# The first expert stage of a two-block kernel: every second panel from the 32nd as split fp32r products, and the weight stream of both expert stages in half panels

## The chip, the cores and the metric

The kernel runs on one core of one Trainium2 chip. The metric is the device time of one execution in microseconds; the median of three runs before the change is 3483.83 (3479.95 to 3484.11).

## What is computed

The reference runs 256 tokens of width 2048 through two blocks. The first (three mixers and a gated feed-forward layer) and the first half of the second (pooling and attention) are not touched by the change. What matters is the second block's expert layer, where each token has 8 x 16 of 16384 experts:

```python
def peer(xn, w_pq, sub_k1, sub_k2, expert_u, expert_v):
    ...
    eidx = e1 * PEER_NKEYS + e2
    gates = jax.nn.softmax(vs, axis=-1).astype(xn.dtype)
    ...
    def block(args):
        xb, ib, gb = args
        act = jax.nn.gelu(jnp.einsum('tkd,td->tk', expert_u[ib], xb))
        return jnp.einsum('tk,tkd->td', act * gb, expert_v[ib])
```

Everything is float32. After the layer a gated projection ends the block.

## The kernel before

All weights come as one stream of panels of 128 x 2048 float32 (1 MB). SyncE (SP) brings them into `ring`, a buffer of two panels, in four quarter transfers of 128 x 512 each. A panel is used in one of two ways. A *plain* panel is multiplied as it lies, in float32. A *split* panel is first divided: ScalarE copies each quarter, rounded, to `whi` (type fp32r; line 504), VectorE or GpSimd (POOL) subtracts that from the quarter into `wlo` (lines 517, 2271), and TensorE adds up the products of the upper and lower parts with those of x. There is one `whi` and one `wlo`: an upper quarter of the next split panel waits until TensorE has used the same quarter of the last one.

The expert layer has two stages. **The first** (`eu`, 128 panels, all plain) computes the activations of all 16384 experts for 192 of the 256 tokens (`TD`): `project_plain` makes 16 products of 192 columns a panel (line 761), into four PSUM banks in turn, and ScalarE takes each result through gelu into `A` (`expert`). **The second** (`ev`, 128 panels, all split, `accumulate_experts`) multiplies A by the gates, divides it too, and adds up the output in eight PSUM banks; VectorE makes all lower parts there (line 2271), the gate products, the lower parts of A's tiles and the own values below.

The other 64 tokens are not multiplied by all experts. Each has its 128 experts fetched: 64 gathers of 128 rows for u (`gather_u`, line 3088) and 64 for v (`gather_v`, line 3095), issued by POOL, two tokens' halves at a time. For each gather of u VectorE makes a dot product of the 128 rows with x in token-major form, `xtm` (line 2237), which ScalarE had copied from PSUM to the buffer `parked`. For each gather of v it makes two weighted additions (line 1464, the own-value halves).

The gates of the 192 tokens are scattered by POOL into a table in DRAM: 192 indirect transfers (line 3107), each of 128 elements, which start when VectorE has finished the routing (`pk_et`), while the first stage runs. After every third scatter POOL issues one gather of u. Gather k of u has one of four buffers (`u_rows`) and waits until dot k-4 is done (`own_step`). When all scatters have landed, POOL loads the gate table in pieces of four panels.

Each engine works through its own list in the order in which the program writes it, and semaphores hold it where it must wait. So what stands in a list behind an instruction that waits, waits too. SP refills a quarter of the ring when the plain panel there has used it (`quarter_used`, `panel_done`) or the split panel there has both its parts (`w_lo_pool`, `w_lo_dve`):

```python
                if split == 2:
                    for q in range(4):
                        if q < 3:
                            sp.wait_ge(quarter_used, turn(i, 6, 3 * quarter_index(n - 2) + q + 1))
                        else:
                            sp.wait_ge(panel_done, turn(i, 2, n - 1))
                        fill(n, q, i)
                    return
```

## Time and profile before

| | |
|---|---|
| median of three runs | 3483.83 us |
| the profiled execution's own time | 3480.06 us |
| its span, first to last instruction | 3478.4 us |
| granted TensorE clock, mean | 0.995 |
| TensorE / VectorE / ScalarE / POOL busy | 98% / 65% / 41% / 44% |
| moved from and to HBM | 798 MB, 229 GB/s over the span |
| first expert stage, first to last product | 2049.0 to 2718.6 us |
| second expert stage, first to last product | 2722.9 to 3354.9 us |

The profile is of one execution. Its share of busy time is an average over many stages; TensorE's ends are modelled, so two products in a row overlap in the rows, and what one costs is read from where the next begins. A DMA share of 1 means that the packets of all queues together took the time of all 16 engines.

### The profile page before, as it was taken

To read this page: it belongs to the slowest core of one execution; us is meant where nothing else is said; L and a number is where in the kernel's file an instruction comes from. 1 tells how busy PE (TensorE), PEld (TensorE's weight loads), DVE (VectorE), ACT (ScalarE), POOL (GpSimd) and SP (SyncE) were. 2 spreads that over 40 slices of the span, in tenths; PEclk is the share of its full clock that TensorE was granted. 3 is DMA by queue.
4 is the path that set the end of the run, shared out by engine and by line. 5 is a ranking of instruction groups with operands and counts; after the bars stand their busy time and mean duration, and the time that the engine had idled before them with its cause. 6 is when DMAs were issued, how large, how long until landed. Compare 5 with 4: busy or idle time off the path is not lost.

```text
span 3478.4 us, 67437 instructions
## 1 busy us (share of the span) xinstructions
PE 3398.6 (98%) x20692; PEld 3071.4 (88%) x20692; DVE 2266.4 (65%) x3642; ACT 1425.6 (41%) x2544; POOL 1528.0 (44%) x1085
## 2 busy tenths in 40 slices
PE   8999999999999999999999999999999899999999
PEld 6889998999888888888979999999999777777789
DVE  6779864755788888334745669322222688889885
ACT  1245455645544444556534420110000355555554
POOL 0027674555544444444515410688888211111114
PEclk9999999999999999999999999999999999999999
DMA  5444444565566665565433656999999999999965
GB/s 177 140 161 154 154 160 137 180 204 182 194 222 224 220 208 185 189 192 167 159 120 134 197 167 202 289 335 337 328 332 328 356 346 340 332 343 338 353 223 170
DMA packets 395926, 798.22 MB, mean 229 GB/s; under 512 B 68800, under 2 KB 68928, under 8 KB 378912
## 3 DMA queue, kind: packets, MB, share of 16 engines
q1 hardware_dynamic: 344304, 630.46, 54.6%
q0 software_dynamic: 51504, 166.19, 14.0%
q8 instruction: 73, 1.20, 0.1%
q14 instruction: 45, 0.37, 0.0%
HBM read 779.60 MB, written 16.88 MB: 229 GB/s over the span
## 4 chain that ended last, share of the span: by engine, by line
PE 44%; DVE 19%; POOL 13%; issue 10%; DMA 9%; ACT 2%; DVEq 2%; SPq 0%; ACTq 0%; POOLq 0%
POOL gates L3107 10%; DMA ring<-stream 8%; PE ps L728 7%; PE ps L721 7%; PE ps L725 7%; PE ps L688 5%; DVE arena L1464 3%; PE ps L838 2%; PE ps L842 2%; PE ps L839 2%; DVE wlo L517 2%; DVE wlo L2271 2%; DVE arena L1458 2%; DVE ps L1882 2%; DVE arena L1461 1%
## 5 line engine op out<-in xcount | busy, mean ns | idle before, releaser
L504 ACT ACTIVATE whi<-ring 128x512 fp32r<-128x512 f32 x1696 | 1037.0, 628 | 941.6 <-PE ps L728 284.1
L517 POOL TENSOR_TENSOR wlo<-ring,whi 128x512 fp32r<-128x512 f32 x458 | 611.9, 1338 | 731.4 <-ACT whi L504 730.6
L517 DVE TENSOR_TENSOR wlo<-ring,whi 128x512 fp32r<-128x512 f32 x448 | 425.0, 967 | 379.7 <-ACT whi L504 355.2
L761 PE MATMUL ps<-arena,ring 128*128 128x192 f32 x4096 | 666.0, 326 | 0.0
L761 PEld LDWEIGHTS ps<-arena,ring 128*128 128x128 f32 x4096 | 665.5, 190 | 0.2 <-issue 0.2
L3107 POOL DMA_INDIRECT gates<-arena x192 | 351.9, 1833 | 213.4 <-DVE arena L2230 155.2
L2378 ACT ACTIVATE arena<-ps 128x256 f32<-128x256 f32 (+5 forms) x307 | 116.6, 380 | 749.6 <-PE ps L761 564.1
L2271 DVE TENSOR_TENSOR wlo<-ring,whi 128x512 fp32r<-128x512 f32 x508 | 339.7, 688 | 72.9 <-ACT whi L504 57.6
L742 PE MATMUL ps<-xhl,whi 128*128 128x512 f32 x1408 | 384.5, 394 | 0.0
L721 PE MATMUL ps<-xhl,whi 128*128 128x256 f32 x1856 | 305.5, 287 | 2.3 <-ACT xhl L578 1.4
L728 PE MATMUL ps<-xhl,wlo 128*128 128x256 f32 x1856 | 299.9, 284 | 4.6 <-POOL wlo L525 2.1
L725 PE MATMUL ps<-xhl,whi 128*128 128x256 f32 x1856 | 301.0, 284 | 1.6 <-DVE xhl L584 1.4
L3095 POOL DMA_INDIRECT arena<-stream,arena x64 | 68.9, 1077 | 514.9 <-DVE parked L1464 505.6
L742 PEld LDWEIGHTS ps<-xhl,whi 128*128 128x128 f32 x1408 | 240.7, 189 | 32.3
L721 PEld LDWEIGHTS ps<-xhl,whi 128*128 128x128 f32 x1856 | 257.8, 192 | 5.3 <-ACT xhl L578 2.1
L728 PEld LDWEIGHTS ps<-xhl,wlo 128*128 128x128 f32 x1856 | 256.7, 192 | 6.2 <-POOL wlo L525 2.8
L725 PEld LDWEIGHTS ps<-xhl,whi 128*128 128x128 f32 x1856 | 257.4, 192 | 3.0 <-DVE xhl L584 2.9
L746 PEld LDWEIGHTS ps<-xhl,wlo 128*128 128x128 f32 x1408 | 215.9, 189 | 32.3 <-DVE wlo L517 2.5
L1458 DVE TENSOR_TENSOR arena<-arena 128x192 f32 (+11 forms) x361 | 234.7, 663 | 12.2 <-ACT arena L2378 5.1
L525 POOL TENSOR_TENSOR wlo<-ring,whi 128x512 fp32r<-128x512 f32 x132 | 180.2, 1387 | 126.5 <-ACT whi L504 125.3
L867 PE MATMUL ps<-whi,pair_tiles 128*128 128x512 f32 x508 | 205.1, 404 | 25.8 <-ACT whi L504 25.6
L746 PE MATMUL ps<-xhl,wlo 128*128 128x256 f32 x1408 | 224.2, 281 | 1.6 <-DVE wlo L517 1.6
(297 smaller groups left out, 5516.8 us busy)
## 6 DMA issues: line engine op xcount, KB each, us to landing
ring<-stream SPq DMA_DIRECT2D x2380, 256.0 KB, 4.0
gates<-arena POOLq DMA_DIRECT2D x16, 768.0 KB, 4.6
arena<-gates POOLq DMA_DIRECT2D x32, 384.0 KB, 9.1
gates<-arena POOLq DMA_INDIRECT x192, 6.2
res<-xT SPq DMA_DIRECT2D x4, 512.0 KB, 7.6
res<-xT POOLq DMA_DIRECT2D x1, 2048.0 KB, 11.0
outT<-res POOLq DMA_DIRECT2D x1, 2048.0 KB, 9.6
parked<-outT POOLq DMA_DIRECT2D x1, 2048.0 KB, 13.5
```

The source lines that it names most:

```text
L504: act.activation(quarters(whi, g), quarters(ring[:, n % SLOTS, :], g), ACT.Copy).then_inc(w_hi, 1)
L517: eng.tensor_tensor(quarters(wlo, g), quarters(ring[:, n % SLOTS, :], g), quarters(whi, g).bitcast(F32), ALU.subtract).then_inc(done, 1)
L721: pe.matmul(out, block(whi, k), hi[k], start=(k == 0), stop=False)
L725: pe.matmul(out, block(whi, k), lo[k], start=False, stop=False)
L728: mm = pe.matmul(out, block(wlo, k), hi[k], start=False, stop=(k == KD - 1))
L742: pe.matmul(ps[:, p % 4, :], block(whi, k), xhl[:, :, k * T:(k + 1) * T], start=(k == 0), stop=False, skip_group_check=True)
L746: mm = pe.matmul(ps[:, p % 4, 0:T], block(wlo, k), xhi[:, k * T:(k + 1) * T], start=False, stop=(k == KD - 1), skip_group_check=True)
L761: mm = pe.matmul(ps[:, p % 4, 0:TD], slot(n, k), nxe[:, k * T:k * T + TD], start=(k == 0), stop=(k == KD - 1))
L867: pe.matmul(ps[:, g, :], hi, whi[:, w], start=first, stop=False)
L1458: return dve.tensor_tensor(out, a, b, op)
L2271: dve.tensor_tensor(quarters(wlo, g), quarters(ring[:, n % SLOTS, :], g), quarters(whi, g).bitcast(F32), ALU.subtract).then_inc((w_lo_pool ...
L3107: pool.indirect_dma_start(gates, bass.IndirectOffsetOnAxis(ap=place[:, c:c + 1], axis=0), weight[:, c:c + 1], None, compute_op=ALU.add).th ...
```

## The change

In the first stage panels 0 to 31 stay plain. From panel 32 on the even panels are split and the odd ones plain. A split panel's upper quarters meet both parts of x in one product of 384 columns (`split_x`, two runs of 192), the lower quarters meet the upper part of x (192 columns); the bank then holds two sums of 192 columns, which VectorE adds into `A` (`add_parts`) before ScalarE's gelu. ScalarE and POOL make the two parts of x once, after the first two panels. VectorE's list now has, for each pair of panels, the four lower quarters, the sum of the pair before, and one or two of the 64 dots. The dots read x from the PSUM banks 4 to 7, where TensorE put it, and the copy to `parked` is gone. `u_rows` has three buffers, so that gather k waits for dot k-3. From the third panel of the first stage to the end of the second, SP moves a panel in two transfers of 128 x 1024, each when both its quarters are free.

```diff
+PLAIN = 32
...
-                  ("eu", NK), ("ev", NK), ("pp", 2), ("pg", 16)):
+                  ("eu", PLAIN), ("mixed", NK - PLAIN), ("ev", NK), ("pp", 2), ("pg", 16)):
...
-            u_high = [parked[:, 4096 + D * k:4096 + D * (k + 1)] for k in range(2)]
+            sums = [parked[:, 1024 * (h + 1):1024 * (h + 2)] for h in range(2)]
+            u_high = parked[:, 6144:6144 + D]
...
-        u_rows = [*spare, *u_high]
+        nxd = nxe.rearrange("p (k t) -> p k t", t=T)[:, :, 0:TD]
+        u_rows = [*spare, u_high]
...
+                if moves_in_halves(n):
+                    for q in (0, 2) if quarter is None else (quarter - 1,):
+                        part = slice(q * QUARTER, (q + 2) * QUARTER)
+                        sp.dma_start(ring[:, n % SLOTS, part], src[:, part]).then_inc(landed[4 * (n % SLOTS) + q], 16)
+                    return
...
-                if split == 2:
-                    for q in range(4):
-                        if q < 3:
+                if split != 1 or moves_in_halves(n):
+                    for q in (1, 3) if moves_in_halves(n) else range(4):
+                        if is_split(n - 2):
+                            per = 4 if split == 1 else 2
+                            for k in range(q // 2 * 2, q + 1) if moves_in_halves(n) else (q,):
+                                sp.wait_ge((w_lo_pool, w_lo_dve)[k % 2], turn(i, per, 2 * split_index(n - 2) + k // 2 + 1))
+                        elif q < 3:
...
+            def project_halved(j, i=None):
+
+                n, p = PANELS["eu"] + j, OUT["eu"] + j
+                pe.wait_ge(evac_done, turn(i, 4, p - 3))
+                for g in range(4):
+                    upper_ready(n, g, i, 2)
+                    for k in range(4 * g, 4 * g + 4):
+                        pe.matmul(ps[:, p % 4, 0:2 * TD], block(whi, k), split_x[:, :, k * TD:(k + 1) * TD], start=(k == 0), stop=False,
+                                  skip_group_check=True)
+                    quarter_ready(n, g, i, 2)
+                    for k in range(4 * g, 4 * g + 4):
+                        mm = pe.matmul(ps[:, p % 4, 0:TD], block(wlo, k), split_x[:, 0, k * TD:(k + 1) * TD], start=False, stop=(k == KD - 1),
+                                       skip_group_check=True)
+                    mm.then_inc(quarter_used if g < 3 else panel_done, 1)
...
-            with pe.Fori(0, NK // 4 - 1) as i:
+            with pe.Fori(0, PLAIN // 4 - 1) as i:
                 for j in range(4, 8):
                     project_plain(j, i)
...
+            with pe.Fori(0, (NK - PLAIN) // 4) as i:
+                for j in range(PLAIN, PLAIN + 4, 2):
+                    project_halved(j, i)
+                    project_plain(j + 1, i)
...
-            for k in range(STEPS):
-                rows = u_rows[k % 4]
-                dve.wait_ge(row_in[k % 4], row_before[k % 4] + 16 * (k // 4 + 1))
-                tell("own_step", dve.tensor_tensor_reduce(rows, rows, xtm, 1.0, 0.0, ALU.mult, ALU.add, own_act[:, k:k + 1]))
+            xtm = ps[:, 4:8, :].rearrange("p b n -> p (b n)")
...
+            def add_parts(j):
+
+                dve.wait_ge(panel_done, PANELS["eu"] + j + 1)
+                dve.wait_ge(evac_done, OUT["eu"] + j)
+                out = ps[:, (OUT["eu"] + j) % 4, :]
+                dve.tensor_reduce(A[:, j * TD:(j + 1) * TD], out[:, 0:2 * TD].rearrange("p (a t) -> p t a", t=TD), AX.X, ALU.add) \
+                    .then_inc(evac_done, 1)
+
+            for m in range(turns):
+                rests_all(dve, PANELS["mixed"] + 2 * m)
+                if m:
+                    add_parts(PLAIN + 2 * m - 2)
+                for k in range(min(STEPS, m * 3 // 2), min(STEPS, (m + 1) * 3 // 2)):
+                    own_dot(k)
...
+            def panel_ahead(j, i=None):
+
+                for g in range(4):
+                    high_quarter(act, PANELS["eu"] + j, g, i, 4, PANELS["eu"] + j - 2)
+                (expert_added if j > PLAIN or i is not None else expert)(j - 2, i)
+                expert(j - 1, i)
...
-                if k >= 4:
-                    pool.wait_ge(S["own_step"], k - 3)
+                b = k % len(u_rows)
+                if k >= len(u_rows):
+                    pool.wait_ge(S["own_step"], k - len(u_rows) + 1)
```

How VectorE's list changes where the routing ends and the dots begin. Names: `ISA ... 128x2048` is a dot and the `128x1` behind it reads its sum. Before:

```order
L2227 COPY arena<-arena 128x128
L2208 COPY arena<-arena 64x64 x4
L2230 COPY arena<-con 128x1
L2237 ISA arena<-arena,parked 128x2048
L2237 ISA arena 128x1
L2237 ISA arena<-arena,parked 128x2048
L2237 ISA arena 128x1
L2237 ISA parked,arena<-parked 128x2048
```

and now:

```order
L2275 COPY arena<-con 128x1
L540 TENSOR_TENSOR wlo<-ring,whi 128x512 x4
L2284 ISA arena<-arena,ps 128x2048
L2284 ISA arena 128x1
L540 TENSOR_TENSOR wlo<-ring,whi 128x512 x4
L2294 TENSOR_REDUCE arena<-ps 128x192
L2284 ISA arena<-arena,ps 128x2048
L2284 ISA arena 128x1
L2284 ISA parked,arena<-parked,ps 128x2048
L2284 ISA arena 128x1
L540 TENSOR_TENSOR wlo<-ring,whi 128x512 x4
L2294 TENSOR_REDUCE arena<-ps 128x192
```

The dots stood in one row of 64; now four lower quarters stand ahead of each one or two of them, and each group of lower quarters stands behind the dots before it.

ScalarE's list at the same place, after the routing's exponential; line 2378 before is 2442 now (gelu of a panel), and 519 copies an upper quarter. Before:

```order
L2378 ACT_TABLE_LOAD
L2378 ACTIVATE arena<-arena 128x256
L2898 UNCONDITIONAL_BRANCH
L2898 ISA
L2378 ISA
L2378 ACT_TABLE_LOAD
L2378 ACTIVATE arena<-ps 128x192
```

and now, where the split panels begin:

```order
L2442 ACTIVATE arena<-ps 128x192 x2
L519 ACTIVATE whi<-ring 128x512 x4
L2442 ACTIVATE arena<-ps 128x192 x2
L519 ACTIVATE whi<-ring 128x512 x4
L2442 ACTIVATE arena<-arena 128x192
L2442 ACTIVATE arena<-ps 128x192
```

Where one gelu followed another, the four upper quarters of the next split panel now stand ahead of the two gelus of the pair before.

## Rows read from the trace of the kernel before

**Rows 1.** The page's headline.
```profile
span 3478.4 us, 67437 instructions
```
**Rows 2.** The page, the chain that ended last, by line.
```profile
POOL gates L3107 10%; DMA ring<-stream 8%; PE ps L728 7%; PE ps L721 7%; PE ps L725 7%; PE ps L688 5%; DVE arena L1464 3%; PE ps L838 2%; PE ps L842 2%; PE ps L839 2%; DVE wlo L517 2%; DVE wlo L2271 2%; DVE arena L1458 2%; DVE ps L1882 2%; DVE arena L1461 1%
```
**Rows 3.** Stretches: us, busy (x instructions) PE, PEld, DVE, ACT, POOL, clock, DMA share, GB/s.
```profile
2215.00:2718.70 503.70, 503.64 (x3100) 503.35 (x3098) 142.72 (x124) 37.87 (x100) 420.66 (x246) 1.00 1.03 331
2718.70:2760.00 41.30, 31.90 (x122) 24.74 (x123) 29.93 (x56) 17.73 (x36) 7.16 (x8) 0.92 0.97 370
2760.00:3354.00 594.00, 572.50 (x2436) 443.33 (x2435) 530.22 (x974) 320.31 (x610) 80.97 (x88) 1.00 0.94 339
```
**Rows 4.** Line 761: count, ns min/median/max, first to last start (two passes each).
```profile
L761 PE MATMUL ps<-arena,ring x4096: 326/326/430, 2049.0 to 2718.3; 128*128 128x192 f32 x196
```
**Rows 5.** Timeline of PE in the up stage: start, us, engine, line.
```profile
900.86 1.08 PE L742 MATMUL ps<-xhl,whi 128*128 128x512 f32 x4
901.78 0.64 PE L746 MATMUL ps<-xhl,wlo 128*128 128x256 f32 x4
902.26 0.63 PE L742 MATMUL ps<-xhl,whi 128*128 128x512 f32 x2
```
**Rows 6.** Timeline of PE after the second expert stage.
```profile
3355.43 0.28 PE L891 MATMUL ps<-con,arena 128*128 128x128 f32 x1
...
3355.94 0.28 PE L891 MATMUL ps<-con,arena 128*128 128x128 f32 x1
```
**Rows 7.** Lines 3107 (scatters, with waits) and 3088 (half of the u gathers).
```profile
L3107 POOL DMA_INDIRECT gates<-arena x192: 1541/1547/3508, 2190.2 to 2703.7; - x192
...
  issue: 58.2, 191
...
L3088 POOL DMA_INDIRECT parked<-expert_rows,arena x32: 998/998/2998, 2211.5 to 2705.5; - x32
...
DMA to landing us min/median/max: 7.0/8.3/10.6
```
**Rows 8.** Timeline, a dot and the scatter behind its start.
```profile
2203.81 2.29 DVE L2237 CUSTOM_DVE_ANT_0 arena<-arena,parked 128x2048 f32<-128x2048 f32 x1 [13.88 <-DMA arena<-expert_rows,arena]
...
2204.10 3.44 POOL L3107 DMA_INDIRECT gates<-arena  x1 [0.30 <-issue]
```
**Rows 9.** Line 2237, the dots.
```profile
L2237 DVE DVE_READ_ACCUMULATOR2_ANT arena<- x64: 76/82/86, 2206.0 to 2718.5; 128x1 f32 x64
L2237 DVE CUSTOM_DVE_ANT_0 arena<-arena,parked x32: 2291/2292/2293, 2203.8 to 2697.8; 128x2048 f32<-128x2048 f32 x32
```
**Rows 10.** Groups from 2760 to 3354 (busy us, mean ns | idle before); last: line 3095.
```profile
L2271 DVE TENSOR_TENSOR wlo<-ring,whi 128x512 fp32r<-128x512 f32 x487 | 325.6, 688 | 63.7 <-ACT whi L504 49.1
L504 ACT ACTIVATE whi<-ring 128x512 fp32r<-128x512 f32 x487 | 287.1, 624 | 180.3 <-DMA ring<-stream 158.2 <-PE ps L872 17.5
...
L1464 DVE SCALAR_TENSOR_TENSOR parked<-arena,parked 128x1024 f32<-128x1024 f32 x123 | 157.3, 1279 | 0.0
...
L3095 POOL DMA_INDIRECT arena<-stream,arena x64: 939/1142/1435, 2718.8 to 3319.1; - x64
```
**Rows 11.** DMA queues and ring issues, 2760 to 3354; last: 2055 to 2185.
```profile
DMA packets 81356, 201.07 MB, mean 339 GB/s; under 512 B 9257, under 2 KB 9257, under 8 KB 73928
...
q1 hardware_dynamic: 70598, 128.55, 62.4%
q0 software_dynamic: 10755, 72.50, 31.8%
...
ring<-stream SPq DMA_DIRECT2D x488, 256.0 KB, 7.2
...
ring<-stream SPq DMA_DIRECT2D x97, 256.0 KB, 3.6
```
**Rows 12.** Timeline of PE where the second expert stage begins.
```profile
2722.90 0.77 PE L867 MATMUL ps<-whi,first_ev 128*128 128x512 f32 x1 [4.25 <-ACT whi L504]
...
2729.14 0.39 PE L867 MATMUL ps<-whi,pair_tiles 128*128 128x512 f32 x1
```

More of the change, by code:

```diff
@@ L86, in _runs @@
     for a, b in zip(names, names[1:]):
-        first, end, split = PANELS[a], NPANELS if b is None else PANELS[b], 1 if a in SPLIT else 2 if a == "eu" else 0
+        first, end, split = PANELS[a], NPANELS if b is None else PANELS[b], 1 if a in SPLIT else {"eu": 2, "mixed": 3}.get(a, 0)
         if runs and runs[-1][2] == split:
@@ L109, in split_index @@
 def split_index(n):
-    return sum(min(n, end) - first for first, end, split in RUNS if split == 1 and first < n)
+    return sum(min(n, end) - first if split == 1 else (min(n, end) - first + 1) // 2
+               for first, end, split in RUNS if split in (1, 3) and first < n)
 def quarter_index(n):
-    return split_index(n) + min(max(n - PANELS["eu"], 0), NK)
+    return sum(min(n, end) - first for first, end, split in RUNS if split and first < n)
 def is_split(n):
-    return any(split == 1 and first <= n < end for first, end, split in RUNS)
+    return any(first <= n < end and (split == 1 or split == 3 and (n - first) % 2 == 0) for first, end, split in RUNS)
 def split_before(n):
@@ L462, in two_blocks_kernel @@
         row_in, row_before = (zeroed_row0, x_back_row1, pos_row2, parked_row3), (256, 16, 16, 16)
+        u_before_v = [16 * len(range(k, STEPS, len(u_rows))) if k < len(u_rows) else 0 for k in range(4)]
         scattered = [sem(f"scattered{b}") for b in range(2)]
@@ L490, in turn, with moves_in_halves, high_quarter @@
             return v if i is None else i * per + v
+        def moves_in_halves(n):
+            return PANELS["eu"] + SLOTS <= n < PANELS["pg"]
         def wait_landed(eng, n, q, i=None, per=0):
-            eng.wait_ge(landed[4 * (n % SLOTS) + q], turn(i, 16 * per // SLOTS, 16 * (n // SLOTS + 1)))
-        def high_quarter(act, n, g, i=None, per=0):
-            before = split_before(n)
+            count = 16 * (n // SLOTS + 1)
+            if moves_in_halves(n):
+                q -= q % 2
+            elif q % 2 and n >= PANELS["pg"]:
+                count -= 16 * ((PANELS["pg"] - PANELS["eu"]) // SLOTS - 1)
+            eng.wait_ge(landed[4 * (n % SLOTS) + q], turn(i, 16 * per // SLOTS, count))
+        def high_quarter(act, n, g, i=None, per=0, before=None):
+            before = split_before(n) if before is None else before
             wait_landed(act, n, g, i, per)
@@ L880, in accumulate_experts, with turn_sums @@
                     one(k, end=(k == NK - 1))
-            def turn_sums(r, rows, own=None):
+            def turn_sums(r, rows, own=False):
                 for g in range(4):
@@ L889, in turn_sums @@
                         bank, at = ps[:, pair_bank(m // 2), :], m % 2 * T
-                        for b in range(2 if own is None else 1):
+                        for b in range(1 if own else 2):
                             mm = pe.transpose(bank[:, at + b * P:at + (b + 1) * P], rows[:, b * D + m * P:b * D + (m + 1) * P], ident)
-                        if own is not None:
+                        if own:
                             pe.matmul(bank[:, at + P:at + TD], rows[:, D + m * P:D + (m + 1) * P], halves, start=True, stop=True,
                                       skip_group_check=True)
-                            mm = pe.matmul(bank[:, at + TD:at + T], own[:, m * P:(m + 1) * P], halves, start=True, stop=True,
+                            mm = pe.matmul(bank[:, at + TD:at + T], sums[m // 8][:, m % 8 * P:(m % 8 + 1) * P], halves, start=True, stop=True,
                                            skip_group_check=True)
@@ L2282, in _ @@
             dve.wait_ge(evac_done, OUT["eu"] + NK)
+            for h in range(2):
+                tell("own_step", dve.memset(sums[h], 0.0))
             with dve.Fori(0, NK // 8 - 1) as i:
@@ L3096, in gather_v @@
                     .then_inc(row_in[k % 4], 16)
+            for q in range(4):
+                c = slice(4 * q * TD, 4 * (q + 1) * TD)
+                hi, lo = (split_x[:, part, c].rearrange("p (k t) -> p k t", t=TD) for part in range(2))
+                pool.wait_ge(x_hi, XQ["eu"] + q + 1)
+                pool.tensor_tensor(lo, nxd[:, 4 * q:4 * q + 4, :], hi.bitcast(F32), ALU.subtract).then_inc((x_lo_pool, x_lo_dve)[q % 2], 1)
             pool.wait_ge(S["pk_et"], 1)
```

72 lines of the change are left out of this document (47 added, 25 removed).

## The prediction

> **What bounds the kernel now.** The span is 3478.4 us [rows 1]; the two expert stages fill it from 2049 to 3355. First the chain that ended last: its largest share is not TensorE but POOL's scatter, line 3107, with 10%, then ring transfers with 8% [rows 2]. So I read the stretches before any duration. In the first expert stage TensorE never rests, but from 2215 on the DMA share is 1.03, and POOL is busy for 421 of 504 us [rows 3]. The stage runs from 2049.0 to 2718.6 [rows 4], 669.6 us for 128 panels, 5.23 each. POOL's stream of 192 scatters and 64 gathers starts at 2190.2 and its last gather starts at 2705.5 and takes 3.0 [rows 7]: it ends at 2708.5, ten us before the last product. The two are level today, and a shorter TensorE is worth only what POOL, and the rows that POOL fetches, let through.
>
> In the second expert stage (2760 to 3354) TensorE is modelled as busy for 572.5 of 594 us, DVE for 530, and the DMA share is 0.94 [rows 3]. The 122 panels there (487 upper quarters, four to a panel [rows 10]) take 4.87 us each. ScalarE sat idle there for 158 us until a ring transfer had landed [rows 10]. That stage hangs on landings.
>
> **The change, part by part.** *Products.* A split panel has 16 products of 384 columns and 16 of 192 in fp32r. In the up stage four products of 512 take 0.92 us (900.86 to 901.78) and four of 256 take 0.48 [rows 5]: 230 and 120 ns. Between them 384 columns are 175 ns. A 192-column product in fp32r stands nowhere. The line through 120 and 230 gives 92; but in the tail one transpose and four passes of 64 columns take 0.51 us together (3355.43 to 3355.94 [rows 6]): 102 ns each, with fresh weights, however few the columns. The other end is the f32 price of the same columns, 327 ns (5.23/16). It is nearest to the neighbour in its own type, 256 columns, so I take 117. A split panel is then 16 x (175 + 117) = 4.67 us, a pair 4.67 + 5.23 = 9.90 instead of 10.46, and 48 pairs give 27 us on TensorE alone: the stage would end at 2216.4 + 48 x 9.90 = 2691.6. At 327 ns a pair is 13.3 us and the stage ends at 2853.
>
> *VectorE.* It now does 192 subtractions of 0.69 us [rows 10], 48 sums of the two runs (from PSUM, no longer than a subtraction) and the 64 dots of 2.29 + 0.08 us [rows 9]: 4 x 0.69 + 0.69 + 1.5 x 2.37 = 7.0 us in a pair of 9.9. There is room. But the order counts: the dots of pair m stand ahead of the subtractions of pair m+1, and TensorE can't begin split panel m+1 without these. The dots, three in two pairs, run out in the 43rd of 48 pairs. Thus five pairs, 49.5 us, are always left after the last dot: **for the stage to end at 2718.6 as now, the last dot must be over by 2668.4** (0.7 us for the first quarter's subtraction between them). Today dots lie on no one's path but POOL's.
>
> *POOL.* Bare, its stream is 192 x 1.547 + 64 x 0.998 + 255 x 0.304 between instructions = 438.4 us [rows 7]; measured, it took 518.3. The other 79.9 us are the dots: a scatter that began at 2204.10, 0.3 us into a dot of 2.29, took 3.44 us and not 1.55 [rows 8]; it goes on where the dot ends. The dots now take x from PSUM, with one operand in SBUF. No row shows such an operation beside a POOL issue, so the 79.9 us lie between gone and kept. I take them as gone: on my reading the two engines meet at SBUF, and one of the dot's operands leaves it. In their place come 192 subtractions with both operands in SBUF: between 0 and their whole 192 x 0.69 = 132 us. The nearest row is the second stage, where such work fills 530 of 594 us and POOL's gathers have a median of 1.142 us instead of 0.998 [rows 3, 7, 10]: 0.144 each at 0.89 of the time. In the new stage the subtractions fill 2.76 of some 10.6 us, so 256 x 0.144 x 0.26/0.89 = 11 us.
>
> The Trainium skill (SBUF — State Buffer, "Who interferes with whom") says that a VectorE instruction with at most one SBUF input does not contend with GpSimd, while one with two contends with GpSimd's reads, and the second to issue is blocked fully until the first ends. The blocking agrees with the stretched scatter. By it the dots would give back all of their 79.9 us, and the subtractions could take up to 132: it speaks for one half of this change and against the other.
>
> *Three row buffers instead of four.* Gather k waits for dot k-3. At the start gather 3 waits for dot 0, which now stands behind the subtractions of panel 32, whose quarters land at about 2216: some 5 us of stall, once. Later a row has three gathers' time (some 21 us) for landing, 8.3 us [rows 7], and dot: hidden, and if that cover goes the rival below is its price.
>
> *The sum of this stage.* POOL ends at 2190.2 + 5 + 438.4 + 11 = 2644.6; its last gather lands 8.3 us after its start, at 2651.9; dot and subtraction end at 2655.0; five pairs later it is 2704.5. TensorE alone: 2691.6. The DMA engines: 1.03 x 503.7 = 519 us of work, less 19 by the larger transfers (next part), 500, at the same share 485 us: 2700. Three bounds within 13 us of each other disturb one another, so I add 4.5 to the latest: 2709, **9.6 us less**.
>
> *Half-panel transfers.* From 2760 to 3354 the ring's queue moved 128.55 MB in 70598 packets in 62.4% of 16 engines' time, the other queue 72.50 MB in 10755 in 31.8% [rows 11]. With a price per packet and one per byte these two equations give 11 ns and 0.040 ns: estimates. The 9257 packets under 512 B are 16 for each of the 576 transfers of all kinds in the stretch; so a panel has 512 data packets (128 rows by four quarters) and 64 small ones, and in halves 256 and 32. The 288 saved are 288 x 11/16 = 0.20 us of 3.02 per panel: 25 us over the second stage if the DMA sets its pace alone, 19 over 96 panels of the first. Against it: a half's refill goes out after the second quarter's subtraction, not the first's. In the second stage that is one own-value half and one subtraction later, 1.28 + 0.69 us [rows 10], for the first half, and about half as much for the second: 1.5 us in a loop of two panels, 96 us over 128 panels if a landing took as long as now. But landings take 7.2 us there and 3.6 with the ring alone [rows 11]; half of it is queue, and with less in flight it shrinks. Ends: -25 and +96. I keep the gain and charge a sixth of the loss, 16: **8 us less**.
>
> *Between the stages.* TensorE idles 4.25 us before 2722.90, and its first panel takes to 2729.14, 6.2 us where 4.53 is usual, at a lower clock (0.92 granted in that stretch [rows 3, 12]). Now the first panel's parts are made ahead, and the last dot is long over; the last gelu, tile copy and subtraction remain, some 2 us: **4 us less**.
>
> Nothing else is on the path: ScalarE's four upper copies of 0.62 us a pair stand where it waited for TensorE; the four copies of x before and the eight part operations now lie under plain panels, before 2190.
>
> Sum: 3480.06 - 9.6 - 4 - 8 = 3458.5 against the profiled execution, which lies 3.8 under the median of the runs; so **3462** for the median.
>
> **The rivals.** *Rows late (slower).* The mechanism: POOL's stream stays long, dots wait for rows, the subtractions behind them wait, TensorE waits. It decides where POOL loses more than 25 us to VectorE and the DMA (2668.4 against 2655.0, and the 11 us). At 50 us the stage ends at 2743.5: 3497. If as much is lost as now, 79.9, it ends at 2773: 3526. The rule of the skill's page, at its full 132 us, would be this rival at its worst: 3578. For it: dots or subtractions that still block; a DMA share of 1.03, at which gathers may land later. Against it: subtractions are short and POOL's gathers in the second stage are little stretched.
>
> *Landings late in the second stage (slower).* The coarser refill is not absorbed: a third of the 96 us, less the 25 gained, and more than that: +10 to +35, 3480 to 3505. For it: ScalarE's 158 us of waiting for landings.
>
> *The DMA was the limit (faster).* Fewer packets speed both stages: the first ends at 2696, the second gains 25: 3432.
>
> *192 columns at the f32 price.* 16 x (175 + 327) = 8.0 us a panel: the stage ends at 2853, +134, near 3605. Only the missing row speaks for it.
>
> **How the numbers follow.** About 0.2%, 7 us, is what a measurement can tell. Forecast 0.50, DMA the limit 0.16, rows late 0.17, landings late 0.11, f32 price 0.06. The likeliest case alone spans 3445 to 3480. The range 3428 to 3508 takes in the case below it, the landings, and the nearer half of late rows, and leaves out the f32 price and the rest. Faster: nine tenths of the forecast, all of the DMA case, a tenth of the late ones: 0.63. Same: 0.11. Slower: 0.26.
>
> **What would show it.** In the changed profile: split pairs 9.9 us apart up to pair 14 or so, then paced by gathers at some 10.6; the 192-column products 117 ns apart; scatters at 1.55 us also beside dots; the last dot near 2655 and the first product of the second stage near 2712; ring issues half as many, with a median landing under 7.2 us. I am wrong if the last dot is later than 2668, if a split panel takes more than 5.2 us with its parts ready, or if a panel of the second stage takes more than 4.87 us.

## The result and the profile after

The changed kernel takes **3506.56 us** (median of four runs, 3503.72 to 3507.62) against 3483.97 for the kernel before beside it (3479.95 to 3484.26): the ratio is 1.0066, with an interval of 1.0049 to 1.0084. It is slower by 22.6 us, where 3462 and "faster" were forecast. The time lies inside the range, at its far end; the sign is wrong.

The page of the changed kernel's profile (headline, chain by line, ring issues with KB each and median us to landing):

```profile
span 3504.3 us, 66889 instructions
...
DMA ring<-stream 13%; PE ps L785 10%; PE ps L752 7%; PE ps L745 7%; PE ps L749 7%; PE ps L712 5%; DVE arena L1509 3%; PE ps L877 2%; PE ps L881 2%; PE ps L878 2%; DVE wlo L532 2%; PE ps L795 2%; DVE wlo L2333 2%; DVE ps L1927 2%; DVE arena L1506 1%
...
ring<-stream SPq DMA_DIRECT2D x1356, 256.0 KB, 3.7
ring<-stream SPq DMA_DIRECT2D x512, 512.0 KB, 6.2
```

Against [rows 2] one thing is gone and one has come: POOL's scatter had 10% of the chain and is no longer named, and ring transfers have risen from 8% to 13%.

The stages, by the rows of their first and last products (count, ns min/median/max, first to last start). Plain product, upper and last lower product of the second stage, of the changed kernel:

```profile
L785 PE MATMUL ps<-arena,ring x2560: 326/326/527, 2051.5 to 2724.8; 128*128 128x192 f32 x197
...
L906 PE MATMUL ps<-whi,first_ev x4: 389/508/792, 2729.1 to 2734.1; 128*128 128x512 f32 x4
...
L911 PE MATMUL ps<-wlo,pair_tiles x508: 387/389/628, 2736.1 to 3380.6; 128*128 128x512 f32 x170
```

and the last lower product before the change, which the rows ahead of the prediction don't have:

```profile
L872 PE MATMUL ps<-wlo,pair_tiles x508: 387/389/628, 2730.0 to 3354.7; 128*128 128x512 f32 x170
```

| from first to last start, us | before | after | difference | forecast |
|---|---|---|---|---|
| up to the first stage | 2049.0 | 2051.5 | +2.5 | 0 |
| first stage | 669.3 | 673.3 | +4.0 | -9.6 |
| between the stages | 4.6 | 4.3 | -0.3 | -4 |
| second stage | 631.8 | 651.5 | +19.7 | -8 |
| behind it | 123.7 | 123.7 | 0 | 0 |

The five differences make 25.9 us, which is the difference of the two spans. The first of them shows nothing of the change: among the runs below the first stage begins anywhere between 2047.2 and 2055.4. Most of the loss is in the second stage, in which the change touches hardly anything but the transfers: their size, and with it when a piece of the ring is refilled and when it may be used.

The stretches of [rows 3], now (us, busy of PE, PEld, DVE, ACT, POOL, clock, DMA share, GB/s):

```profile
2217.50:2725.00 507.50, 484.12 (x3101) 476.06 (x3099) 289.20 (x368) 139.84 (x290) 356.30 (x246) 1.00 1.00 334
2725.00:2770.00 45.00, 38.78 (x158) 29.64 (x157) 37.11 (x72) 21.90 (x44) 7.16 (x8) 0.96 0.90 342
2770.00:3380.00 610.00, 566.53 (x2402) 443.04 (x2402) 522.33 (x959) 311.25 (x600) 83.05 (x86) 0.99 0.88 325
```

In the first stage TensorE was busy for all of its stretch, and now rests for 23 of 507 us. In the second the DMA share has fallen from 0.94 to 0.88: the DMA engines stand idle more, in a stage in which ScalarE waits for landings.

The groups of the second stage, 2770 to 3380, as in [rows 10] (busy us, mean ns, idle before and its releasers), and its queues and ring issues, as in [rows 11]:

```profile
L2333 DVE TENSOR_TENSOR wlo<-ring,whi 128x512 fp32r<-128x512 f32 x480 | 321.5, 687 | 87.3 <-ACT whi L519 72.6
L519 ACT ACTIVATE whi<-ring 128x512 fp32r<-128x512 f32 x478 | 275.4, 622 | 149.2 <-DMA ring<-stream 123.0 <-PE ps L911 20.1
L906 PE MATMUL ps<-whi,pair_tiles 128*128 128x512 f32 x481 | 192.7, 401 | 36.1 <-ACT whi L519 36.0
```
```profile
q1 hardware_dynamic: 34806, 126.76, 59.0%
q0 software_dynamic: 10606, 71.39, 29.3%
...
ring<-stream SPq DMA_DIRECT2D x241, 512.0 KB, 5.9
```

A half lands in 5.9 us, sooner than a quarter did (7.2), and ScalarE waits for landings less, 123.0 us against 158.2. So a transfer doesn't take longer. What grew is SP's own waiting for VectorE, before it can send a refill (total us, times, longest us); the changed kernel over 2770 to 3380, then the kernel before over 2770 to 3354:

```profile
SPq L652 <- DVE wlo L2333: 440.5, 240, 5.5
```
```profile
SPq L619 <- DVE wlo L2271: 293.9, 365, 2.4
```

Each wait is more than twice as long (1.84 us against 0.81); there are fewer of them, and for one panel they make 3.6 us against 2.4. During a wait SP asks for nothing new.

### The profile page after: what moved, and what is told of

It reads as the page before. It is cut to its first block, busy times and chain, and to the rows that moved or that the text cites. A ratio compares the mean times of both kernels' runs of the same rounds, so it can differ in the third digit from the quotient of the medians.

```text
span 3504.3 us, 66889 instructions
## 1 busy us (share of the span) xinstructions
PE 3380.4 (96%) x20692; PEld 3048.8 (87%) x20692; DVE 2404.3 (69%) x3882; ACT 1521.5 (43%) x2730; POOL 1472.3 (42%) x1089
## 4 chain that ended last, share of the span: by engine, by line
PE 59%; DVE 15%; DMA 13%; issue 7%; ACT 2%; DVEq 1%; POOL 1%; SPq 0%; ACTq 0%; POOLq 0%
DMA ring<-stream 13%; PE ps L785 10%; PE ps L752 7%; PE ps L745 7%; PE ps L749 7%; PE ps L712 5%; DVE arena L1509 3%; PE ps L877 2%; PE ps L881 2%; PE ps L878 2%; DVE wlo L532 2%; PE ps L795 2%; DVE wlo L2333 2%; DVE ps L1927 2%; DVE arena L1506 1%
## 5 line engine op out<-in xcount | busy, mean ns | idle before, releaser
L519 ACT ACTIVATE whi<-ring 128x512 fp32r<-128x512 f32 x1888 | 1141.1, 628 | 1218.1 <-DMA ring<-stream 443.3
L532 DVE TENSOR_TENSOR wlo<-ring,whi 128x512 fp32r<-128x512 f32 x448 | 424.7, 966 | 380.0 <-ACT whi L519 355.5
L785 PE MATMUL ps<-arena,ring 128*128 128x192 f32 x2560 | 432.3, 328 | 21.5 <-DMA ring<-stream 21.2
L785 PEld LDWEIGHTS ps<-arena,ring 128*128 128x128 f32 x2560 | 416.0, 191 | 27.8 <-DMA ring<-stream 27.6
L2333 DVE TENSOR_TENSOR wlo<-ring,whi 128x512 fp32r<-128x512 f32 x508 | 340.4, 687 | 93.0 <-ACT whi L519 77.4
L3205 POOL DMA_INDIRECT gates<-arena x192 | 305.5, 1591 | 180.3 <-DVE arena L2275 122.1
L745 PE MATMUL ps<-xhl,whi 128*128 128x256 f32 x1856 | 305.5, 287 | 2.2 <-ACT xhl L593 1.4
L752 PE MATMUL ps<-xhl,wlo 128*128 128x256 f32 x1856 | 300.0, 284 | 5.0 <-POOL wlo L540 2.4
L540 DVE TENSOR_TENSOR wlo<-ring,whi 128x512 fp32r<-128x512 f32 x196 | 126.4, 689 | 242.7 <-ACT whi L519 241.3
L2442 ACT ACTIVATE arena<-ps 128x256 f32<-128x256 f32 (+5 forms) x259 | 99.7, 385 | 323.4 <-PE ps L785 137.5
```

The costliest lines, as they stand in the source:

```text
L519: act.activation(quarters(whi, g), quarters(ring[:, n % SLOTS, :], g), ACT.Copy).then_inc(w_hi, 1)
L532: eng.tensor_tensor(quarters(wlo, g), quarters(ring[:, n % SLOTS, :], g), quarters(whi, g).bitcast(F32), ALU.subtract).then_inc(done, 1)
L540: eng.tensor_tensor(quarters(wlo, g), quarters(ring[:, n % SLOTS, :], g), quarters(whi, g).bitcast(F32), ALU.subtract).then_inc((w_lo_pool ...
L745: pe.matmul(out, block(whi, k), hi[k], start=(k == 0), stop=False)
L752: mm = pe.matmul(out, block(wlo, k), hi[k], start=False, stop=(k == KD - 1))
L785: mm = pe.matmul(ps[:, p % 4, 0:TD], slot(n, k), nxe[:, k * T:k * T + TD], start=(k == 0), stop=(k == KD - 1))
```

## The experiments

Twelve kernels, with lengths by the same three rows of each one's profile. Ratios are to the kernel before on the same chip; the medians of that were 3480.35 to 3484.64.

| run | median us | ratio, interval | first stage | between | second stage |
|---|---|---|---|---|---|
| before | 3483.97 | | 669.3 | 4.6 | 631.8 |
| after | 3506.56 | 1.0066 (1.0049 to 1.0084) | 673.3 | 4.3 | 651.5 |
| halves in the first stage only | 3478.38 | 0.9983 (0.9971 to 0.9995) | 678.9 | 1.7 | 628.2 |
| before, halves in the second alone | 3510.11 | 1.0079 (1.0053 to 1.0104) | 669.8 | 7.4 | 656.5 |
| quarters everywhere | 3472.47 | 0.9969 (0.9957 to 0.9981) | 661.0 | 1.6 | 629.2 |
| halves, dots four in three pairs | 3508.13 | 1.0070 (1.0042 to 1.0098) | 670.7 | 2.5 | 655.4 |
| quarters freed in pairs | 3523.92 | 1.0118 (1.0103 to 1.0132) | 665.1 | 1.7 | 678.5 |
| halves, own value later | 3492.76 | 1.0024 (1.0012 to 1.0037) | 671.8 | 3.9 | 643.2 |
| quarters used in pairs | 3509.14 | 1.0070 (1.0055 to 1.0085) | 665.5 | 1.7 | 663.7 |
| **quarters, dots four in three** | **3458.47** | **0.9923 (0.9911 to 0.9935)** | 644.6 | 2.9 | 632.7 |
| quarters freed and used in pairs | 3637.85 | 1.0463 (1.0444 to 1.0483) | 678.5 | 3.2 | 774.7 |
| quarters, 4/3, own value later | 3459.83 | 0.9936 (0.9923 to 0.9950) | 643.1 | 3.3 | 633.2 |
| quarters, 4/3, own value last | 3453.12 | 0.9916 (0.9901 to 0.9931) | 642.4 | 3.5 | 632.8 |
| quarters, 4/3, half v rows | 3408.61 | 0.9790 (0.9773 to 0.9808) | 645.2 | 3.4 | 583.0 |

The lengths are of the one execution that was profiled. That of "halves in the first stage only" was the slowest of its ten, 13 us above their median, so its first stage reads long; that of "quarters everywhere" was the fastest of its ten, 7.4 us below their median, so its stages read short.

### Where the loss is: halves taken out of one stage, or put in alone

```diff
-            return PANELS["eu"] + SLOTS <= n < PANELS["pg"]
+            return PANELS["eu"] + SLOTS <= n < PANELS["ev"]
```

> The changed kernel with quarter transfers again in the second expert stage. Theory A (the second stage lost its 19.7 us because a half is released and landed later than a quarter): the second stage goes back from 651.7 to about 632 us, the first stays near 673; the whole about 3486. Rival B (the second stage is longer because of what the changed first stage leaves behind it, in buffers and transfers): it stays near 650 and the whole near 3505.

The converse, on the kernel before (the waits and the refill of the change, for these panels only):

```diff
+        def moves_in_halves(n):
+
+            return PANELS["ev"] <= n < PANELS["pg"]
```

> The kernel before with half transfers in the second expert stage and nothing else. Theory A: the second stage grows from 632.0 to about 652 us, the whole to about 3503. Rival B: the second stage stays at 632, the whole at 3484.

And no halves at all:

```diff
-            return PANELS["eu"] + SLOTS <= n < PANELS["pg"]
+            return False
```

> The changed kernel with quarter transfers in both stages. Theory C (the first stage is paced by what the DMA engines can move while POOL's gathers run: a pair of panels and one and a half gathers are 3.5 MB, 10.5 to 10.7 us at 343 GB/s): more packets cost the first stage some 5 to 15 us, 673.5 becomes 680 to 690, split pairs 10.7 to 10.9 us apart. Rival D (the first stage is paced by late landings of halves into two slots): it becomes shorter, 650 to 665. The second stage about 632 by theory A.

The last lower product of the second stage in each of the three:

```profile
L911 PE MATMUL ps<-wlo,pair_tiles x508: 387/389/632, 2741.6 to 3364.2; 128*128 128x512 f32 x170
```
```profile
L887 PE MATMUL ps<-wlo,pair_tiles x508: 387/389/632, 2735.4 to 3384.7; 128*128 128x512 f32 x170
```
```profile
L909 PE MATMUL ps<-wlo,pair_tiles x508: 386/389/632, 2716.1 to 3339.7; 128*128 128x512 f32 x170
```

With quarters the second stage is 628 or 629 us long, behind either first stage (632 in the kernel before, 633 in a run below); with halves it is 652, and 657 where nothing else of the change is there. By the medians, halves in the second stage cost 28.2 us (3506.56 less 3478.38) or 25.6 (3510.11 less 3484.49), and halves in the first another 5.9. Without any, the change is *faster* than the kernel before by 12 us. Theory A, that the halves themselves make the second stage longer, holds; theory C, by which the throughput of the DMA engines set the first stage's pace, falls, since that stage is shorter with quarters; its rival, late landings of halves into two slots, fits.

What the first stage then waits for is seen in the rows of its dots. Quarters everywhere:

```profile
L783 PE MATMUL ps<-arena,ring x2560: 325/326/430, 2047.9 to 2708.9; 128*128 128x192 f32 x197
```
```profile
L2282 DVE CUSTOM_DVE_ANT_0 arena<-arena,ps x43: 2273/2278/2289, 2219.9 to 2654.4; 128x2048 f32<-128x2048 f32 x43
...
its engine sat idle before it (us, times) until:
  DMA parked<-expert_rows,arena: 55.5, 15
  DMA arena<-expert_rows,arena: 21.3, 19
```

The changed kernel, at the same places (first: what products of plain panels waited for, total us, times, longest us):

```profile
PE ps L785 <- DMA ring<-stream: 21.2, 18, 2.6
```
```profile
L2284 DVE CUSTOM_DVE_ANT_0 arena<-arena,ps x43: 2270/2275/2280, 2223.7 to 2667.7; 128x2048 f32<-128x2048 f32 x43
L2284 DVE CUSTOM_DVE_ANT_0 parked<-parked,ps x21: 2286/2287/2289, 2235.3 to 2659.2; 128x2048 f32<-128x2048 f32 x21
its engine sat idle before it (us, times) until:
who waited for it (us, times):
```

With halves the products of TensorE's plain panels waited 21.2 us, 18 times, for the ring, and no dot ever waited for a row. With quarters these products wait for next to nothing (0.1 us), and it is the rows that are late, 76.8 us in 34 dots; the lower parts stand behind the dots in VectorE's list, and TensorE's products with them waited 11.7 us for VectorE. The halves had hidden the bound that the prediction named.

### Fewer dots in a pair, with halves and with quarters

```diff
-                for k in range(min(STEPS, m * 3 // 2), min(STEPS, (m + 1) * 3 // 2)):
+                for k in range(min(STEPS, m * 4 // 3), min(STEPS, (m + 1) * 4 // 3)):
```

> The changed kernel with the 64 dots spread over all 48 pairs (four in three pairs instead of three in two). Theory C: a pair then has 3.33 MB, about 10.2 us at 343 GB/s, but no quick pairs are left at the end; 48 x 10.2 against 10.5 on average now: the first stage 655 to 666, 8 to 18 us shorter, and the DMA share stays near 1 to its end. Rival D: a pair stays at 10.5 on average, the first stage at 670 to 676. Rival E (the gathers, not the bytes, come late and hold VectorE): the first stage is longer, since the last dot stands at the very end. The second stage stays near 651.

> Quarter transfers everywhere, and four dots in three pairs instead of three in two. Theory P (with quarters the first stage hangs on POOL's rows: VectorE sat idle 76.8 us before dots until a row had landed, and a pair with 1.5 dots asks POOL for 4.5 scatters and 1.5 gathers, 10.3 us or more, against TensorE's 9.9): with 4/3 of a dot POOL needs 9.2 us a pair, the pace falls to TensorE's, the stage ends at 2692 to 2699 instead of 2709 and the time is 3456 to 3463. Theory T (ring landings or TensorE's own waits set the pace): the dots are then spread over all pairs and the end stays at 2706 to 2712, the time near 3472.

With halves the time doesn't move (3508.13 against 3506.56), and the first stage is within 3 us. With quarters the first stage falls by another 16.4 us:

```profile
L783 PE MATMUL ps<-arena,ring x2560: 326/326/430, 2054.3 to 2698.9; 128*128 128x192 f32 x197
```
```profile
L2282 DVE CUSTOM_DVE_ANT_0 arena<-arena,ps x43: 2275/2278/2289, 2226.2 to 2695.0; 128x2048 f32<-128x2048 f32 x43
...
its engine sat idle before it (us, times) until:
who waited for it (us, times):
  POOL arena L3179: 23.8, 12
```

The dots no longer wait for rows; POOL waits for the dots. Theory P holds. From panel 32 (2054.3 + 32 x 5.23 = 2221.7) to 2698.9 a pair takes 9.94 us, where a pair undisturbed took 9.8 in the changed kernel (split panels began at 2261.53 and 2271.34). So in the changed kernel as it stands three things stood one behind the other: the ring with halves, the rows at three dots in two pairs, and TensorE. The same edit is worth nothing under the first bound and 14 us under the second. This version beats both kernels, by 0.65 to 0.89% against the one before.

### Why halves cost: late release, late landing

A half can go out only when both its quarters are free, and be used only when all of it is there. Two kernels have one of the two rules each, with quarter transfers; a third has both, which is the halves' timing without their larger packets. Freed in pairs (the waits for landings stand as with single quarters):

```diff
-                    for q in (0, 2) if quarter is None else (quarter - 1,):
-                        part = slice(q * QUARTER, (q + 2) * QUARTER)
-                        sp.dma_start(ring[:, n % SLOTS, part], src[:, part]).then_inc(landed[4 * (n % SLOTS) + q], 16)
+                    for q in range(4) if quarter is None else (quarter - 1, quarter):
+                        sp.dma_start(quarters(ring[:, n % SLOTS, :], q), quarters(src, q)).then_inc(landed[4 * (n % SLOTS) + q], 16)
```

> The changed kernel with quarter transfers again, but the two quarters of a half still go out together, when both are free; each quarter can be used as soon as it has landed. Theory R (the cost of the halves is the late release): the second stage stays near 652 us and the first near 673; the time stays near 3506. Theory L (the cost is the late landing: a first quarter can't be used until its half is there): the stages fall to the lengths with single quarters, 629 and 661; the time falls to about 3472. Shares in between measure the two.

Used in pairs, on quarters everywhere:

```diff
+            if PANELS["eu"] + SLOTS <= n < PANELS["pg"] and q % 2 == 0:
+                eng.wait_ge(landed[4 * (n % SLOTS) + q + 1], turn(i, 16 * per // SLOTS, count))
             eng.wait_ge(landed[4 * (n % SLOTS) + q], turn(i, 16 * per // SLOTS, count))
```

> The converse: quarter transfers that go out one by one, each when its quarter is free, but whoever uses the first quarter of a half also waits for the second to land. Theory R: both stages as with single quarters, 629 and 661, the time near 3472. Theory L: the second stage near 652, the first near 673, the time near 3506.

Both edits in one kernel:

> Both restrictions at once on quarter transfers: the two quarters of a half go out together and are used only when both have landed, which is the timing rule of the halves without their larger packets. Second stage with single quarters 629, freed in pairs 678, used in pairs 664, halves 652. Theory S (the two delays add): 629 + 49 + 35 = 713, so the larger packets saved about 60. Theory O (one hides in the other): about 679, so the larger packets saved about 27, near the 25 that the prediction had for them. The first stage: 665 alone in either case; theory S 669 or more, theory O 665.

The last lower products (freed in pairs, used in pairs, both), and the stretch 2750 to 3330 of the last:

```profile
L906 PE MATMUL ps<-wlo,pair_tiles x508: 387/389/628, 2722.2 to 3395.1; 128*128 128x512 f32 x170
```
```profile
L909 PE MATMUL ps<-wlo,pair_tiles x508: 387/389/628, 2726.2 to 3384.3; 128*128 128x512 f32 x170
```
```profile
L908 PE MATMUL ps<-wlo,pair_tiles x508: 387/389/632, 2735.3 to 3504.4; 128*128 128x512 f32 x170
```
```profile
2750.00:3330.00 580.00, 485.73 (x1906) 368.89 (x1904) 414.96 (x759) 243.31 (x474) 68.00 (x70) 0.94 0.78 275
```

Neither theory was right alone. Against 629, and with quarter transfers, the late release costs 49 us and the late landing 35; both together cost 145, which is more than the sum, so for the second stage theories S and O both fall. With both, the DMA share drops to 0.78, and TensorE rests so much that its granted clock falls to 0.94 (a mean of its two levels, 1.0 being 2.4 GHz and 0.5 1.2 GHz), which lengthens its products too (403 to 424 ns on average in the first upper product's group). The real halves, with the same two rules, cost only 22. So a single transfer of 512 KB serves the rules far better than two of 256 KB sent together; why by so much isn't settled. One thing is seen: from issue to landing a quarter of such a pair took 6.5 to 7.0 us (median, 2750 and 2770 to 3330) and a whole half 5.9, though the DMA engines were busier with the halves. The engines' time per byte is not the reason: in 2770 to 3330 one MB of the ring's queue took 47.5 us of one engine's time with both rules and 45.4 with halves (share x 560 x 16 / MB), 5% more for a stage that is 19% longer.

One step of the release can be moved without touching a transfer:

```diff
-                    own_value_half(k - 1, i)
                     value_rest(k, 1, i)
+                    own_value_half(k - 1, i)
```

> The changed kernel with one edit in the second stage: each own-value half (1.28 us) stands behind the second quarter's subtraction instead of ahead of it, so that the first half of each panel is free 1.28 us earlier. Theory R: the second stage falls by 10 to 20 us, from 652 to 632 to 642, the time to 3486 to 3496. Theory L: the release was not late for anything, the second stage stays at 652 and the time within 4 us of 3506.

The second stage falls from 651.5 to 643.2. That is 8.3 us by freeing the first half of each panel 1.28 us earlier; 10 to 20 had been expected. So the release is part of the cost of the halves. How their 20 to 25 us divide between release and landing isn't shown: with quarter transfers each of the two rules alone costs more than that.

### What the second stage hangs on with quarters

The own-value half is moved as in the last run, now on quarters with four dots in three pairs:

> The kernel with quarter transfers and four dots in three pairs, with each own-value half behind the second quarter's subtraction instead of ahead of it. Theory R (refills go out late for lack of a free quarter): the second quarter's refill goes out 1.28 us earlier in every panel; the second stage falls from 633 by 4 to 10 us, as the 8 us with halves, and the time from 3458 to 3448 to 3454. Theory M (with quarters the DMA engines set the pace, share 0.95): no change, 3456 to 3461.

Then it is moved further, behind `value_rest(k, 3, i)`:

> The same, with the own-value half behind the fourth quarter's subtraction, so that the second to fourth quarters are all free earlier, but the next panel's first lower quarter stands behind 1.28 us of it. Theory R: the second stage falls by 8 to 20 us, to 613 to 625. Theory M: no change. Theory W (TensorE then waits for the first lower quarter): the stage grows by 5 to 40 us and TensorE's wait for VectorE before the first lower product, 17.4 us now, grows by as much.

Both leave the second stage where it was (633.2 and 632.8 against 632.7): an earlier release buys nothing there, as theory M has it, and theory W's loss didn't come. The medians, 3459.83 and 3453.12 on another chip, have ratios whose intervals overlap with that of the run without the edit; 3453.12 lies 3 us under the 3456 to 3461 that theory M had for the first of the two.

```diff
+        half_rows = stream.rearrange("n p (a d) -> (n p a) d", d=1024)
...
-                pool.indirect_dma_start(v_rows[k % 4], None, stream_rows, bass
+                pool.indirect_dma_start(v_rows[k % 4][:, 0:1024], None, half_rows, bass
```

The second half of each of these buffers isn't fetched, and the rows that are come from other places of the stream.

> The kernel with quarter transfers and four dots in three pairs, whose gathers of v fetch 1024 elements a row instead of 2048: half of each fetched row is left out, nothing else changes. Theory M (with quarters the DMA engines set the second stage's pace, share 0.95): the gathers take 32% of the engines' time there, about half of it goes, and the stage falls from 633 towards TensorE's own 128 panels of 4.53 us, 580: 590 to 605, the time 3415 to 3432. Theory R (the release of quarters sets the pace, whatever the load): the stage stays within 5 us of 633, the time 3453 to 3460.

Last lower product; stretch 2720 to 3280; ring landings there:

```profile
L910 PE MATMUL ps<-wlo,pair_tiles x508: 388/389/402, 2710.5 to 3286.3; 128*128 128x512 f32 x170
```
```profile
2720.00:3280.00 560.00, 559.62 (x2468) 462.20 (x2467) 539.69 (x991) 321.41 (x619) 85.98 (x89) 1.00 0.91 310
```
```profile
ring<-stream SPq DMA_DIRECT2D x494, 256.0 KB, 4.3
```

With less to fetch the stage takes 583.0 us, about TensorE's own 128 x 4.53 = 580: it fell further than theory M had asked, and the time, 3408.61, lies below its 3415 to 3432. Theory R falls. So with quarters it is the load of the DMA engines that sets the second stage's pace, and not the release. That rests on the two own-value runs and this one and not on the share of 0.95 by itself, since a share can be higher: it was 1.03 in the first stage before. Of the edits tried, only less work for the DMA engines made this stage shorter than with quarters; the halves, which leave the engines idle more (0.88), made it longer.

## Why the prediction was wrong, step by step

**Half-panel transfers, "8 us less" for the second stage: measured 19.7 more.** This is the step that failed, and both its numbers did. *The gain.* "11 ns and 0.040 ns", worked out from the two queues together, made 25 us. By [rows 11] a panel asked for 3.02 us of 16 engines; by the same lines after it asks for 59.0% x 610 / 120.9 panels (126.76 MB) = 2.98. The packets became half as many and twice as long: 84 ns each (62.4% x 594 x 16 / 70598) and now 165 (59.0% x 610 x 16 / 34806). So a packet saved is worth some 3 ns and all of them 6 us, not 25. The fault was to give both queues one price per byte; one of them fetches scattered rows of 8 KB, the other streams. *The loss.* Of 96 us I charged a sixth, 16, since "with less in flight it shrinks". The landing did shrink, from 7.2 to 5.9. But 19.7 + 6 = 26 us of loss came through, and the run on the kernel before gives 25 + 6 = 31: between a quarter and a third, if the 6 came through whole. No row stood for the sixth. The sentence "that stage hangs on landings" was right, and it spoke against so small a share. The late landing, a first quarter held up by its half, was not in the sum at all; alone, with quarter transfers, it costs 35 us. (The term has a slip besides: 25 and 16 make 9 less, not 8.) The prediction's own sign of being wrong, a panel of this stage over 4.87 us, came: 651.5 / 128 = 5.09.

**First stage, "9.6 us less": measured 4.0 more, and with quarters 8.3 less.** The step that failed is the same one: the halves were given only their gain here, 19 us in the bound "the DMA engines ... 2700", and no loss; the ring's landings with halves then became the latest bound, and it wasn't in the sum. That DMA bound wasn't one either. Without the 19 us it stands at 2215 + 503.7 = 2718.7, and quarters ended the stage at 2708.9, with four dots in three pairs at 2698.9. A stretch of the former (columns as above):

```profile
2230.00:2690.00 460.00, 446.88 (x2872) 440.61 (x2872) 280.75 (x351) 139.66 (x270) 346.77 (x241) 1.00 1.05 349
```

So the 1.03 and 331 GB/s of [rows 3] were not the most that the engines could give. The other bounds that the prediction reckoned for this stage are borne out where the halves are gone: 2709 was forecast for a start at 2049.0, 660.0 us, and quarters give 661.0 (2047.9 to 2708.9), in an execution that was 7.4 us faster than their median, so that the closeness is in part luck; the last dot was to end at 2655, and ends at 2656.7; POOL's last gather starts at 2645.9, where its stream was to end at 2644.6. In the changed kernel the last dot ends at 2670.0, past the 2668.4 that the prediction gave as its limit, though no dot waited for a row: the subtractions ahead of the dots waited for ScalarE, 241 us in this stage (145 with quarters), and ScalarE for the ring, 285 us (245).

**Products: right.** In the changed kernel (PE, start, us):

```profile
2716.32 0.89 PE L795 MATMUL ps<-split_x,whi 128*128 128x384 f32 x4
2717.05 0.58 PE L799 MATMUL ps<-split_x,wlo 128*128 128x192 f32 x4
2717.47 0.72 PE L795 MATMUL ps<-split_x,whi 128*128 128x384 f32 x3
```

384 columns take 183 ns (0.73/4), 192 take 105 (0.42/4), where 175 and 117 were taken from [rows 5] and [rows 6]: 4.60 us a split panel instead of 4.67. The rival's f32 price was three times too high, and the rival falls with it.

**POOL's scatters beside dots: right.** The 79.9 us went:

```profile
L3205 POOL DMA_INDIRECT gates<-arena x192: 1540/1547/2060, 2192.6 to 2654.6; - x192
```

The longest is 2.06 us; 3.51 was the longest in [rows 7]. A scatter that begins 0.8 us into a dot takes 1.57 us, where the one in [rows 8] took 3.44:

```profile
2508.70 2.28 DVE L2284 CUSTOM_DVE_ANT_0 arena<-arena,ps 128x2048 f32<-128x2048 f32 x1
...
2509.49 1.57 POOL L3205 DMA_INDIRECT gates<-arena  x1 [0.30 <-issue]
```

The Trainium skill (SBUF — State Buffer, "Who interferes with whom") says that a VectorE instruction with at most one SBUF input, outside its two-port modes, does not contend with GpSimd. The trace agrees: the dots now have one SBUF input, and last 2.28 us, where they lasted 2.29. The price of the subtractions, 11 us, came out at some 13: 305.5 us of scatters less 192 x 1.547 are 8.5, and 65.3 us of 61 gathers less 61 x 0.998 are 4.4. So of the 132 us that the subtractions, with two SBUF inputs, might have cost at most, some 13 came.

**Three row buffers: right.** The stall at the start is 7.6 us (5 forecast), and with it POOL waited for dots 15.6 us in six gathers:

```profile
2226.21 0.99 POOL L3181 DMA_INDIRECT arena<-expert_rows,arena  x1 [7.57 <-DVE arena L2284]
```

**Between the stages, "4 us less": measured 0.3.** ScalarE's copies of the next stage's first panel were to be made ahead. With halves their quarters landed so late that they began 1.0 us before the last plain product (2724.8); with quarters 3.8 us before (2708.9). The timeline of ScalarE and of TensorE in the changed kernel, and the stretch of its first panel; then the same with quarters everywhere (of before: [rows 12]):

```profile
2723.83 2.40 ACT L519 ACTIVATE whi<-ring 128x512 fp32r<-128x512 f32 x4 [7.45 <-DMA ring<-stream]
...
2729.13 0.79 PE L906 MATMUL ps<-whi,first_ev 128*128 128x512 f32 x1 [3.96 <-DVE first_ev L1503]
```
```profile
2729.00:2735.20 6.20, 6.07 (x20) 4.92 (x21) 4.95 (x9) 1.35 (x3) 0.00 (x0) 0.74 0.98 412
```
```profile
2705.08 2.57 ACT L517 ACTIVATE whi<-ring 128x512 fp32r<-128x512 f32 x4 [5.25 <-DMA ring<-stream]
...
2710.53 0.50 PE L904 MATMUL ps<-whi,first_ev 128*128 128x512 f32 x1 [1.34 <-DVE first_ev L1501]
```
```profile
2710.50:2715.20 4.70, 4.67 (x21) 3.88 (x22) 4.00 (x7) 1.26 (x2) 1.75 (x2) 1.00 0.94 296
```

After 1.34 us of rest the first panel ran at a granted clock of 1.00 and took 4.7 us, after 3.96 us at 0.74 and took 6.2. With quarters everywhere the step is worth 3.0 and 1.5 us, the 4 that were forecast and a little more; with four dots in three pairs, where dots stand to the stage's end, the gap is 2.9 and the step worth less.

**The rivals.** "Landings late in the second stage" is what happened, and it had 0.11. The stage's +19.7 lies in the middle of its +10 to +35; the whole time, 3506.56, lies just past its 3505, since the first stage and the step between lost their gains too. "Rows late" did not: no dot waited. "The DMA was the limit" had the right bound for the second stage, as the half-row run shows, and the wrong consequence, since halves hardly make less work for the engines. The 0.11 for late landings was too small: the 0.63 for faster took the saved packets for sure, and for these no row stood but a fit over two queues.

Without the half-panel step of the second stage the sum is 3480.06 - 9.6 - 4 = 3466.5 for a profiled execution and 3470.3 for the median; with quarters everywhere the median is 3472.47. That the two are so close is in part luck, since without halves the prediction's DMA bound would have left the first stage no gain.

## What to carry to other kernels

Where a stage waits on transfers through few buffers, the size in which a buffer is given back and taken up can cost more than larger transfers save: ask for both, the wait until all of a piece is free and the wait until all of it is there, before asking what larger pieces save. An earlier release than the load of the DMA engines lets through buys nothing, as the two own-value runs with quarters show. A price per packet is read from the same queue with two sizes of packet; fitted over two queues of different kinds it can be off by several times. And an edit that shows no effect may lie behind another bound: four dots in three pairs was worth nothing with halves and 14 us without.

## What was unexpected of the hardware

Packets of the ring took 84 ns for quarters (rows of 2 KB) and 165 for halves (4 KB), small ones counted in: the engines' time per MB fell by 1.5% only. The Trainium skill (DMA: Bandwidth & Descriptors, "Bandwidth") advises to batch transfers to 1 MiB or more. Here the step from 256 to 512 KB, with the later release and the later use that came with it, cost 20 to 28 us in the stage that hung on them. And two 256 KB transfers, sent and used together, were far worse than one of 512 KB (774.7 against 651.5 us for the same stage).
